# A causal depthwise convolution of width 31: five channel tiles as block products over four stacked shifts, three tiles wholly on VectorE

### What does this kernel compute?

```python
def reference(x, ...):
    for layer in range(2):
        h = _rmsnorm(x, g_mix[layer])
        if layer == 0:
            ...                                            # mixers, output projection
        else:
            x = x + _conv_module(h, ...)
        h = _rmsnorm(x, g_ffn[layer])
        x = x + _swiglu(h, f_wg[layer], f_wu[layer], f_wd[layer])   # width 2816
    return _rmsnorm(x, g_final)

def _conv_module(h, w1, b1, w_dw, b_dw, ln_g, ln_b, w2, b2):
    z = h @ w1 + b1                        # 1024 -> 2048
    a, g = jnp.split(z, 2, axis=-1)
    z = a * jax.nn.sigmoid(g)
    zp = jnp.pad(z, ((0, 0), (30, 0), (0, 0)))
    z = lax.conv_general_dilated(zp, w_dw[:, None, :], window_strides=(1,), padding='VALID',
        dimension_numbers=('NWC', 'WIO', 'NWC'), feature_group_count=1024) + b_dw      # w_dw: (31, 1024)
    z = jax.nn.silu(_layernorm(z, ln_g, ln_b))
    return z @ w2 + b2
```

### What does the change do?

For the tiles 0, 1, 3, 5 and 7 all taps go to TensorE in another form. ScalarE and VectorE copy z of a tile into `stacked`: for each of four groups c of 32 channels, four copies shifted by 0 to 3 positions lie on the four quarters of the partitions. A product of a 128 x 32 block (four taps, a diagonal of 32 channels for each) with 128 columns of it makes four taps of 32 channels, and writes one quarter of the output partitions; 8 such steps over 4 groups make a tile, with channels on the partitions. ScalarE copies the sum out with its bias, and TensorE turns it to positions. The tiles 2, 4 and 6 have all 31 taps on VectorE. The blocks are built by five VectorE operations in the first feed-forward layer; no diagonals are built. The order of the work in the conv stage, the banks, and the places of the w_hi and w_lo copies change with it.

```diff
@@ -60,9 +60,12 @@
 RING = 5
 
 
-PE_TAPS = (10, 10, 12, 11, 11, 10, 14, 18)
-VE_TAPS = tuple(CONV_W - a for a in PE_TAPS)
-DIAGONALS = 64
+VE_TILES = (2, 4, 6)
+MM_TILES = tuple(n for n in range(D // P) if n not in VE_TILES)
+STACK = 4
+BLOCK = P // STACK
+TAP_GROUPS = -(-CONV_W // STACK)
+STACK_BUFS = 4
 WARM_UP = 9
 X2_STEP = 5
 HALO_BLOCK = 4
...
         a_lo = put("a_lo", [P, FT, OWN], dt=F32R)
-        diagonals = put("diagonals", [P, 64, P])
-        gate_s = put("gate_s", [P, 3, QUERIES])
+        at_stack = place["now"]
...
+        z = put("z", [P, NT, TAIL + OWN + 2])
         s_lo = put("s_lo", [P, NT, OWN], dt=F32R)
...
-        acc = put("acc", [P, NT, 2, OWN])
+        acc = put("acc", [P, len(VE_TILES), 2, OWN])
+        y_mm = put("y_mm", [P, len(MM_TILES), OWN])
...
@@ -333,20 +343,24 @@
             return (norm - 1) * (NT + 1) + n + 1
 
...
-        def tile_of_diagonal(i):
-            return next(n for n in range(NT) if i < sum(PE_TAPS[:n + 1]))
-
-        def weight_of_diagonal(i):
-
-            n = tile_of_diagonal(i)
-            at = COLS["c_dw"] + (n + 1) * CONV_W + i - sum(PE_TAPS[:n + 1])
-            return chan[:, at:at + 1]
+        def y_bank(g):
+            return (7, 4, 0)[g]
 
         def y_tok(n):
+            return ps[:, y_bank(n // 3), (n % 3) * P:(n % 3 + 1) * P]
+
+        STACKED_BY = ((0, 2), (2, 0), (4, 0), (6, 0), (7, 3))
+
+        def stack_copies(i, half):
+
+            n = MM_TILES[i]
+            for c in range(half * STACK // 2, (half + 1) * STACK // 2):
+                for s in range(STACK):
+                    yield (stacked[s * BLOCK:(s + 1) * BLOCK, i % STACK_BUFS, c, :],
+                           z[c * BLOCK:(c + 1) * BLOCK, n, s:s + TAIL + OWN + 2 - STACK])
+
+        def s_turn(n):
             return ps[:, 5 + n // 3, (n % 3) * P:(n % 3 + 1) * P]
...
+            pool.memset(z[:, :, TAIL + OWN:TAIL + OWN + 2], 0.0).then_inc(z_padded, 1)
...
-            def taps(n):
-
-                pe.wait_ge(z_ready, n + 1)
-                pe.wait_ge(diagonals_set, min(sum(PE_TAPS[:n + 1]), DIAGONALS))
-                if sum(PE_TAPS[:n + 1]) > DIAGONALS:
-                    pe.wait_ge(diagonals_late, sum(PE_TAPS[:n + 1]) - DIAGONALS)
-                for k in range(PE_TAPS[n]):
-                    tap = VE_TAPS[n] + k
-                    last = pe.matmul(y_tok(n), z[:, n, tap:tap + OWN], diagonals[:, (sum(PE_TAPS[:n]) + k) % DIAGONALS, :],
-                                     start=(k == 0), stop=False)
+            def taps(i):
+
+                for ready, count in zip((z_stacked, z_stacked_ve), STACKED_BY[i]):
+                    if count:
+                        pe.wait_ge(ready, count)
+                pe.wait_ge(blocks_set, i + 1)
+                if i >= 2:
+                    pe.wait_ge(y_copied, i - 1)
+                for j in range(TAP_GROUPS):
+                    for c in range(STACK):
+                        last = pe.matmul(ps[c * BLOCK:(c + 1) * BLOCK, 5 + i % 2, 0:OWN], blocks[:, i, c * TAP_GROUPS + j, :],
+                                         stacked[:, i % STACK_BUFS, c, j * STACK:j * STACK + OWN], start=j == 0, stop=j == TAP_GROUPS - 1)
                 last.then_inc(taps_done, 1)
 
-            def add_acc(n):
-
-                pe.wait_ge(acc_ready, n + 1)
-                pe.wait_ge(tap_done, sum(VE_TAPS[:n + 1]) - n - 1)
-                pe.matmul(y_tok(n), acc[:, n, 0, :], ident[:, :], start=False, stop=False)
-                pe.matmul(y_tok(n), acc[:, n, 1, :], ident[:, :], start=False, stop=True).then_inc(y_done, 1)
+            def bank_free(g):
+
+                if g:
+                    pe.wait_ge(z_ready, 5 + g)
+
+            def turn_y(i):
+
+                n = MM_TILES[i]
+                bank_free(n // 3)
+                pe.wait_ge(y_copied, i + 1)
+                pe.transpose(y_tok(n), y_mm[:, i, :], ident[:, :]).then_inc(y_done[n // 3], 1)
+
+            def add_acc(i):
+
+                n = VE_TILES[i]
+                bank_free(n // 3)
+                pe.wait_ge(acc_ready, i + 1)
+                pe.wait_ge(tap_done, (i + 1) * (CONV_W - 1))
+                pe.matmul(y_tok(n), acc[:, i, 0, :], ident[:, :], start=True, stop=False)
+                pe.matmul(y_tok(n), acc[:, i, 1, :], ident[:, :], start=False, stop=True).then_inc(y_done[n // 3], 1)
 
...
@@ -817,26 +850,28 @@
             tail_stats()
             conv_products(1, range(NT // 2, NT))
             pair(1)
-            pair(2)
+            for n in range(2, 6):
+                pair(n)
             taps(0)
-            pair(3)
+            pair(6)
+            taps(1)
+            turn_y(0)
+            pair(7)
+            taps(2)
+            turn_y(1)
             add_acc(0)
-            pair(4)
-            taps(1)
+            taps(3)
+            turn_y(2)
             add_acc(1)
-            pair(5)
-            pair(6)
-            taps(2)
+            taps(4)
+            turn_y(3)
             add_acc(2)
-            pair(7)
-            for n in range(3, NT):
-                taps(n)
-                add_acc(n)
+            turn_y(4)
 
             pe.wait_ge(z_ready, NT)
             for n in range(NT):
                 pe.wait_ge(x_biased, n + 1)
-                last = pe.transpose(ps[:, 3 + n // 4, (n % 4) * P:(n % 4 + 1) * P], x_plus[:, n, :], ident[:, :])
+                last = pe.transpose(ps[:, 2 + n // 4, (n % 4) * P:(n % 4 + 1) * P], x_plus[:, n, :], ident[:, :])
             last.then_inc(x_turned, 1)
             for g in range(3):
...
-            def late_diagonals(n):
-                for i in range(max(sum(PE_TAPS[:n]), DIAGONALS), sum(PE_TAPS[:n + 1])):
-                    se.wait_ge(taps_done, tile_of_diagonal(i - DIAGONALS) + 1)
-                    se.activation(diagonals[:, i % DIAGONALS, :], ident[:, :], ACT.Copy, scale=weight_of_diagonal(i)).then_inc(diagonals_late, 1)
+            def stack(i, half):
+
+                se.wait_ge(z_ready, MM_TILES[i] + 1)
+                se.wait_ge(z_padded, 1)
+                if i >= STACK_BUFS:
+                    se.wait_ge(taps_done, i - STACK_BUFS + 1)
+                for into, taken in stack_copies(i, half):
+                    last = se.activation(into, taken, ACT.Copy)
+                last.then_inc(z_stacked, 1)
+
+            def add_b2(n):
+                se.activation(x_plus[:, n, :], xq[:, n, own_cols], ACT.Identity, bias=gain("c_b2", n)).then_inc(x_biased, 1)
+
+            def copy_y(i):
+
+                se.wait_ge(taps_done, i + 1)
+                se.activation(y_mm[:, i, :], ps[:, 5 + i % 2, 0:OWN], ACT.Identity, bias=gain("c_bdw", MM_TILES[i])).then_inc(y_copied, 1)
 
             for n in range(NT):
-                sigmoid(n)
-                if n >= 1:
-                    se.activation(x_plus[:, n - 1, :], xq[:, n - 1, own_cols], ACT.Identity, bias=gain("c_b2", n - 1)).then_inc(x_biased, 1)
-                if n < UNIT_BUFS:
-                    high(PROJ_UNIT + n)
-                if n == NT - 2:
-                    late_diagonals(NT - 2)
-            late_diagonals(NT - 1)
-            se.activation(x_plus[:, NT - 1, :], xq[:, NT - 1, own_cols], ACT.Identity, bias=gain("c_b2", NT - 1)).then_inc(x_biased, 1)
+                add_b2(n)
+            sigmoid(0)
+            sigmoid(1)
+            stack(1, 0)
+            sigmoid(2)
+            stack(1, 1)
+            high(PROJ_UNIT)
+            sigmoid(3)
+            high(PROJ_UNIT + 1)
+            stack(2, 0)
+            sigmoid(4)
+            stack(2, 1)
+            high(PROJ_UNIT + 2)
+            sigmoid(5)
+            stack(3, 0)
+            copy_y(0)
+            sigmoid(6)
+            stack(3, 1)
+            copy_y(1)
+            high(PROJ_UNIT + 3)
+            sigmoid(7)
+            stack(4, 0)
+            copy_y(2)
             se.activation(small[:, 62:63], eps, ACT.Sqrt)
+            copy_y(3)
+            copy_y(4)
+            high(PROJ_UNIT + 4)
             se.wait_ge(y_moments, 1)
             se.activation(small[:, 58:59], small[:, 57:58], ACT.Sqrt, bias=eps).then_inc(ln2_root, 1)
             se.activation(small[:, 63:64], eps, ACT.Silu)
+            high(PROJ_UNIT + 5)
             for n in range(NT):
                 se.wait_ge(s_turned, n // 3 + 1)
                 se.activation(s_all[:, n, :], s_turn(n), ACT.Silu, scale=gain("c_ln_g", n), bias=gain("c_ln_b", n)).then_inc(s_silu, 1)
                 if n == 3:
...
-
-                            step, all_steps = NT * (g - 1) + k, NT * (GROUPS - 1)
-                            for i in range(step * DIAGONALS // all_steps, (step + 1) * DIAGONALS // all_steps):
-                                ve.tensor_scalar(diagonals[:, i, :], ident[:, :], weight_of_diagonal(i), None, ALU.mult).then_inc(diagonals_set, 1)
+                        if layer == 0 and g == 0 and k < STACK - 1:
+
+                            added_eye = ident[:, 0:BLOCK] if k == 0 else eye_stack[:, :]
```

(146 more changed lines are left out.)

### What does the profiler show before the change?

The page is one execution under the profiler, slowest core; times in us unless marked ns, Lnnn a source line. Parts: engine busy times, 40 slices in busy tenths (PEclk is TensorE's granted clock), DMA queues, the critical chain, the costliest instruction groups (busy, mean ns, idle before and its releaser), DMA issues.

```text
span 477.2 us, 7594 instructions; the slowest of 8 cores (474.2 to 477.2 us)
## 1 busy us (share of the span) xinstructions
PE 455.1 (95%) x2955; PEld 381.2 (80%) x2955; DVE 342.7 (72%) x651; ACT 265.3 (56%) x396; POOL 13.6 (3%) x15
## 2 busy tenths in 40 slices
PE   3999999999989999999999999999989799999994
PEld 3989888888869967676787676999987577889883
DVE  0988356044563877988789744999976969997992
ACT  2942250133356767575576534544828599877972
POOL 1620000000000000000000000000000000000000
PEclk9999999999999999999999999999998899999998
DMA  7988994052200968885589999755662699999921
GB/s 201 330 222 276 316 327 145 0 168 99 88 1 2 297 231 258 275 253 188 176 257 301 342 343 312 258 187 189 196 223 84 186 295 312 331 311 319 336 117 46
DMA packets 19924, 104.94 MB, mean 220 GB/s; under 512 B 2352, under 2 KB 5296, under 8 KB 8752
## 3 DMA queue, kind: packets, MB, share of 16 engines
q1 hardware_dynamic: 19744, 104.28, 67.8%
q10 hardware_dynamic: 144, 0.17, 0.3%
HBM read 103.92 MB, written 0.52 MB: 219 GB/s over the span
## 4 chain that ended last, share of the span: by engine, by line
PE 88%; DVE 4%; ACT 2%; DMA 2%; POOL 2%; issue 1%; SPq 0%; ACTq 0%; DVEq 0%; POOLq 0%
PE ps L648 14%; PE ps L652 13%; PE ps L649 13%; PE ps L499 9%; PE ps L774 7%; PE ps L676 6%; PE ps L801 4%; PE ps L463 4%; PE ps L613 4%; DMA x_raw<-in_x_band 2%; POOL band_sumsq L421 2%; PE ps L594 2%; PE ps L514 2%; PE ps L528 1%; PE ps L661 1%; DVE w_lo L1304 1%
## 5 line engine op out<-in xcount | busy, mean ns | idle before, releaser
L1304 DVE TENSOR_TENSOR w_lo<-wring,w_hi 128x1024 fp32r<-128x1024 f32 (+1 forms) x148 | 168.0, 1162 | 27.3 <-ACT w_hi L962 24.9
L962 ACT ACTIVATE w_hi<-wring 128x1024 fp32r<-128x1024 f32 (+1 forms) x148 | 146.4, 1011 | 61.6 <-PE ps L652 53.9
L652 PE MATMUL ps<-w_hi,h_lo 128*128 128x512 f32 (+1 forms) x192 | 72.2, 376 | 2.5 <-DVE h_lo L1494 2.5
L648 PE MATMUL ps<-w_hi,h_hi 128*128 128x512 f32 (+1 forms) x192 | 74.1, 386 | 0.0
L649 PE MATMUL ps<-w_lo,h_hi 128*128 128x512 f32 (+1 forms) x192 | 72.0, 375 | 0.0
L652 PEld LDWEIGHTS ps<-w_hi,h_lo 128*128 128x128 f32 x192 | 36.5, 190 | 9.5 <-DVE h_lo L1494 3.0
L648 PEld LDWEIGHTS ps<-w_hi,h_hi 128*128 128x128 f32 x192 | 36.5, 190 | 8.8 <-issue 2.5
L649 PEld LDWEIGHTS ps<-w_lo,h_hi 128*128 128x128 f32 x192 | 36.6, 191 | 6.0
L1438 DVE SCALAR_TENSOR_TENSOR acc<-z,chan,acc 128x128 f32<-128x128 f32 x136 | 36.9, 341 | 0.0
L648 PE MATMUL ps<-w_hi,a_hi 128*128 128x512 f32 x88 | 35.2, 400 | 0.0
L649 PE MATMUL ps<-w_lo,a_hi 128*128 128x512 f32 x88 | 34.6, 393 | 0.0
(11 more groups left out here) (223 smaller groups left out, 730.4 us busy)
## 6 DMA issues: line engine op xcount, KB each, us to landing
wring<-in_w_up SPq DMA_DIRECT2D x40, 1024.0 KB, 7.7
wring<-in_w_dn SPq DMA_DIRECT2D x22, 1024.0 KB, 10.6
wring<-in_w_mix SPq DMA_DIRECT2D x13, 1024.0 KB, 16.3
wring<-in_w_conv SPq DMA_DIRECT2D x8, 1024.0 KB, 10.8
wring<-in_w_up_last SPq DMA_DIRECT2D x8, 512.0 KB, 5.8
wring<-in_w_proj SPq DMA_DIRECT2D x4, 1024.0 KB, 6.2
x_raw<-in_x_band SPq DMA_DIRECT2D x8, 352.0 KB, 9.6
bias<-in_near SPq DMA_DIRECT2D x1, 1024.0 KB, 20.3
```

What stands on the lines that cost most here:

```text
L648: pe.matmul(into, x_hi, w_hi[:, buf, cols], start=start, stop=False)
L652: return pe.matmul(into, x_lo, w_hi[:, buf, cols], start=False, stop=stop)
L962: se.activation(w_hi[:, buf, 0:words], unit_in(j), ACT.Copy).then_inc(hi_ready, 1)
L1304: ve.tensor_tensor(w_lo[:, buf, 0:words], unit_in(j), w_hi[:, buf, 0:words].bitcast(F32), ALU.subtract).then_inc(lo_ready, 1)
```

### How long did it take before?

| | before |
|---|---|
| time, median of 3 runs | 478.12 us (477.67 to 507.83) |
| the profiled execution's own time | 479.01 us |
| its span, slowest core (core 4) | 477.2 us (cores 474.2 to 477.2) |
| granted TensorE clock, core 4 | 0.990 |
| PE busy | 455.1 us (95%), 2955 instructions |
| DVE busy | 342.7 us (72%), 651 instructions |
| ACT busy | 265.3 us (56%), 396 instructions |
| POOL busy | 13.6 us (3%) |
| chain that ended last | PE 88%, DVE 4%, ACT 2%, DMA 2%, POOL 2% |

### What happened to the run time?

Run time went down by 1.2%.

The changed kernel takes 472.31 us (median of 4 runs, 472.21 to 472.36) against 478.24 us for the kernel before beside it. The ratio is 0.988, 95% interval 0.986 to 0.990: 5.9 us less. One of the four runs of the kernel before, 507.83 us, was in a slower state of the chip; its other three have a median of 478.12 us, and set against those the gain is 5.8 us.

The account below looks back on a forecast made before the run. With overlapping products, VectorE was to bound the conv stage, ending it at 346.7 instead of 355.2 us: 8.5 gained, less 1.0 for the w_hi copy and about 1 for the clock, net -6.5, giving 471.6 us, range 466 to 486.

Parts of the forecast that it names:

- Four products side by side: Conv stage, TensorE: four products writing different output quarters overlap, so a tile costs about 1.8 us, perhaps 3; held likely.
- The price without overlap: Conv stage, other side: without overlap taps cost 35.7 us against 21.4; some 13 us more, 491 us; no separate chance given.
- VectorE sets the end: Conv stage: VectorE's 35.7 us of work from z of tile 2 ends at 346.7 instead of 355.2, gaining 8.5.
- The copies fit in ScalarE's waits: Conv stage: ScalarE's 56 copies, some 17 us, fit in its waits but delay sigmoids by a microsecond or two.
- TensorE has room and its last tile ends within VectorE's sum: End of conv stage: TensorE's last tile starts after z of tile 7, near 341, and ends within VectorE's sum.
- A microsecond for a slower clock in front of the projection: Before the projection: TensorE idles for a longer stretch, giving back about 1 us through a slower clock.
- The w_hi copy in front of the Silus, 1.0 us: After the conv stage: the w_hi copy now ahead of the eight Silus gives back 1.0 us on the path.
- No gain from the diagonals no longer built: First feed-forward layer: diagonals no longer built save nothing, since TensorE was full there.

### Why was the prediction right, and where single terms missed?

The forecast was 471.6 us, 6.5 less than before; measured were 472.31, which is 5.9 less. The main cause of the gain is that the change makes both engines of the conv stage, TensorE and VectorE, lighter at once. The stage, from the scaling of h to the aggregation of the statistics, went from 54.7 to 47.6 us (median of the cores). Both engines are needed for that: with 29 of TensorE's 96 taps left out of the kernel before (6.5 us of it) and VectorE's taps untouched, the stage lost only 2.1 us, because VectorE stood close behind: in the kernel before it ended its last tap at 351.7 us, TensorE its last addition at 354.6, and VectorE's wait in front of the last statistics, 2.3 us on the slowest core, went down to 0.2. The other 5 us need a lighter VectorE, which has 93 taps now instead of 152. TensorE can take over the rest only because its new products are cheap.

In the steps below, z of a tile is the gated product that the convolution reads.

- **Four products side by side: right.** The forecast took 1.8 us, perhaps 3, for a tile, on the condition that products writing different quarters of the output partitions overlap. A tile took 1.95 us, 0.03 us per instruction where a 128-column tap took 0.11. With the same products ordered quarter by quarter a tile took 5.96 us, the stage 61.8, and the kernel 499.5 us against 483.7 for the changed one beside it, 1.9% above the kernel before. The Trainium skill, "TensorE: Matmul & The Clock Gate", section "Measured speedup vs the span model", has 2.38 times for three column tiles of 32 at N=512. The traces here agree in kind: 3.1 times (5.96 / 1.95) for four of them in float32 at 128 columns.
- **The price without overlap: too high.** The forecast gave 13 us more than before for that case, with 0.11 us an instruction; its own terms (35.7 less 21.4 and 2.2, plus 2.0) add up to 14.1. The kernel ordered by quarter took 9.5 us more than the one before beside it (499.5 against 489.99), as an instruction costs 0.093 us there.
- **VectorE sets the end, with 35.7 us from z of tile 2 (at 311) to 346.7: right up to z of tile 7, only in part behind it.** On the slowest core z of tile 2 came at 312.1, 1.1 us later; VectorE's work from there was 34.4 us, 1.3 less than the sum, mostly as a tap took 0.26 us and not 0.27; and it waited 1.0 us. So the last statistics ended at 347.5. That the three misses nearly cancel is luck. Nine taps left out ahead of z of tile 7 (2.4 us) shortened the stage to 44.1 us, from 46.4 on the cores whose clock held and 47.7 as the median. Nine left out behind it left the median at 47.7 and became a wait of 3.53 us. Behind z of tile 7 there is a second way to the end: eight copies on ScalarE (2.7 us), the y copy queued behind them, a turn and two additions, the last tile of taps, another y copy and turn. At TensorE's full clock it is level with VectorE's own work (stage 46.4 us, and 46.1 with the nine late taps left out); at the lower clock it is the longer one.
- **The copies fit in ScalarE's waits: wrong in place, small in size.** Their sum was right, 18.5 us busy for 56. But the sigmoid of tile 2 stood behind eight of them (2.7 us), and VectorE, whose next work was z of that tile, sat idle for 3.57 us. The forecast had a delay of one or two microseconds there.
- **TensorE has room and its last tile ends within VectorE's sum: true at the full clock only.** The trace has TensorE take its work in the order of the program. The last tile's taps needed ScalarE's eight copies, and a turn that needed a y copy queued behind these stood in front of them. So TensorE waited 3.06 us, from 338.9 to 341.9, of which 2.5 us for the copies. On seven of eight cores the granted clock then fell to 1.2 GHz: the last tile took 2.91 us on the slowest core, 3.64 at worst and 1.95 where the clock held, and the stage 47.6, 48.8 and 46.4 us with it. In the run with nine earlier taps left out that wait was 0.8 us, the clock stayed at 2.4 GHz and all cores had 44.1 or 44.2. In the run with a w_hi copy moved behind this stage, six cores reached its end with TensorE later, which then waited 1.6 us; their last tile took 1.95 us and their stage was 46.4 us as well. So it is the clock behind the wait that costs time, and not the wait. No run moves the turn behind the taps, so what that order costs by itself is not shown.
- **A microsecond for a slower clock in front of the projection: right as a median, not on the slowest core.** From the projection's first product to the start of the second addition of its sums to x, seven cores took 11.5 us before and one, the slowest, 13.0. After, four took 11.4 to 11.5 and four, the slowest again among them, 12.9 to 13.0; on those with 12.9 or more the granted clock was at 1.2 GHz for part of the stretch. That is 0.7 us as the median and nothing on the slowest core. The clock's cost in the last taps, about 1.2 us of the stage (47.6 against 46.4), was not in the forecast.
- **The w_hi copy in front of the Silus, 1.0 us: 0.8.** From the aggregation to the projection's first product it is 3.11 us before and 3.91 after; with the copy moved behind the fourth Silu it was 3.12.
- **No gain from the diagonals no longer built: right.** From 95 to 294 us VectorE's busy time fell from 134.3 to 129.3 us; TensorE's stayed at 196.38 of 199.

On the slowest cores: 0.5 us earlier into the stage, 7.1 in it, 0.8 given back behind it, which leaves 6.8; the span fell by 6.7 us, from a profiled execution of 479.01 us, which is 0.9 above the median of the kernel before that the forecast started from. As medians of the cores: 0.1 us later into the stage, 7.1 in it, 0.8 and 0.7 given back, which leaves 5.5, and the span fell by 5.5. Against the forecast the last statistics came 0.8 us late (347.5 for 346.7); for that the slowest core lost nothing more to the clock in front of the projection, and the w_hi copy cost 0.2 less.

### What carries over to other kernels?

Products with 32 output columns are worth stacking when neighbours in the queue write different quarters of the output partitions; ordered by quarter, the same products cost three times as much here, so look at the order of the inner loop first. When two engines end within 3 us of each other, lightening one gives at most that gap: here 6.5 us off TensorE alone gave 2.1. Count both sums before moving work, and then look for the third engine that the new copies go through. Behind the last input, add up the path over all engines and queues in order, not one engine's sum: 2.4 us of VectorE removed there were worth 0.3 at best, the same 2.4 us ahead of it 2.3, and 3.5 as the median, since they also shortened a wait of TensorE behind which the clock fell.

### What did the hardware show unexpectedly?

- Weight loads of 32 columns over all 128 rows overlap too: each is recorded with 110 ns, and 64 of them span 1.69 us, one every 26 ns. Ordered quarter by quarter they span 5.69 us.
- A wait of TensorE of 3.1 us in a stretch where it had been busy was followed by 1.2 GHz in the last tile on seven of eight cores in the kernel after (the last tile at 1.95 us on core 5 only), and on 21 of 26 over all traces that have this wait. After one of 1.6 us (six cores) and one of 0.8 us (eight cores) the last tile took 1.95 us on all. So the length of the wait alone does not settle it.
- A lower clock can hide in one figure and show in another: in the stretch from the projection's first product to its second addition to x, the slowest core took 13.0 us in both kernels, while the number of cores that took 12.9 or more rose from one to four.
- A float32 product of 32 output columns, one after the other, costs 0.093 us an instruction, against 0.11 with 128 output columns: narrow products are hardly cheaper unless they overlap.
